# A new order for the opening of an encoder block on eight cores: four phases, token rows and halo apart, V weights later

**Profile.** How to read it: one execution, slowest core, us unless ns; L and a number is a source line. 1 busy time by engine, 2 the same in 40 slices (tenths; PEclk the granted TensorE clock), 3 DMA queues, 4 the chain that set the end, 5 groups by cost and what they waited for, 6 DMA issues and landing times.

```text
span 1141.9 us, 15721 instructions; the slowest of 8 cores (1135.9 to 1141.9 us)
## 1 busy us (share of the span) xinstructions
PE 1119.3 (98%) x5582; PEld 546.4 (48%) x5690; DVE 523.7 (46%) x750; ACT 266.6 (23%) x439; POOL 141.0 (12%) x257
## 2 busy tenths in 40 slices
PE   7989999999999999999999999999999999999997
PEld 3445555444444444444455555554444444444444
DVE  1835465322248434512467545642222763442356
ACT  1224323111114333100012343221111343330000
POOL 4302200000011010200120121000000101000000
PEclk9999999999999999999999999999999999999999
DMA  9986676355556674674367439555443717444412
GB/s 142 164 152 130 131 135 121 58 82 84 93 91 97 107 115 79 111 123 74 74 115 143 102 98 185 98 94 83 69 64 53 121 38 127 79 80 81 78 56 92
DMA packets 48219, 114.71 MB, mean 100 GB/s; under 512 B 20496, under 2 KB 20880, under 8 KB 47632
## 3 DMA queue, kind: packets, MB, share of 16 engines
q0 software_dynamic: 25056, 88.23, 47.9%
q1 hardware_dynamic: 23088, 25.48, 8.1%
HBM read 189.33 MB, written 8.39 MB: 173 GB/s over the span
## 4 chain that ended last, share of the span: by engine, by line
PE 93%; DMA 4%; POOL 1%; issue 1%; DVE 0%; ACT 0%; DVEq 0%; POOLq 0%; ACTq 0%
PE ps L264 93%; DMA ring<-wblk 2%; DMA regR<-xT 2%; POOL t L585 0%; POOL regR L150 0%; POOL ring L150 0%; ACT t L502 0%; DVE regQ L911 0%; DVE regQ L916 0%; DVE regQ L583 0%; DVEq L1007 0%; DVE st L930 0%; DVE regQ L928 0%; DVE st L932 0%; DVE t L588 0%
## 5 line engine op out<-in xcount | busy, mean ns | idle before, releaser
L264 PE MATMUL ps<-regR,ring 128*128 128x512 bf16 (+1 forms) x3267 | 651.1, 355 | 10.6 <-DMA regR<-xT 4.2
L264 PEld LDWEIGHTS ps<-regR,ring 128*128 128x128 bf16 x3328 | 318.9, 98 | 325.6 <-issue 15.1
L264 PE MATMUL ps<-ring,regP 128*128 128x512 bf16 (+1 forms) x1035 | 220.5, 372 | 1.5 <-DMA ring<-wblk 0.4
L150 POOL DMA_DIRECT2D ring<-wblk x144 | 77.1, 540 | 701.5 <-PE ps L264 696.7
L264 PEld LDWEIGHTS ps<-ring,regP 128*128 128x128 bf16 x1056 | 103.3, 98 | 118.7 <-issue 0.9
L264 PE MATMUL ps<-regP,ring 128*128 128x512 bf16 x628 | 143.1, 379 | 0.6
L878 DVE TENSOR_TENSOR regP<-t 128x512 bf16<-128x512 f32 x128 | 87.7, 692 | 116.5 <-ACT t L877 116.5
L755 DVE TENSOR_TENSOR t<-ps,t 128x512 f32<-128x512 f32 x64 | 44.1, 691 | 180.3 <-ACT t L753 180.0
L877 ACT ACTIVATE t<-ps 128x512 f32<-128x512 f32 x128 | 75.9, 597 | 136.0 <-PE ps L264 128.1
L264 PEld LDWEIGHTS ps<-regP,ring 128*128 128x128 bf16 x640 | 62.6, 98 | 75.5
L753 ACT ACTIVATE t<-ps,colv 128x512 f32<-128x512 f32 x64 | 43.8, 687 | 189.7 <-PE ps L264 189.7
(11 more groups left out here) (67 smaller groups left out, 483.9 us busy)
## 6 DMA issues: line engine op xcount, KB each, us to landing
ring<-wblk POOLq DMA_DIRECT2D x128, 512.0 KB, 7.6
bigW<-wbig POOLq DMA_DIRECT2D x4, 2048.0 KB, 21.8
regQ<-x SPq DMA_DIRECT2D x16, 512.0 KB, 5.6
y<-regQ SPq DMA_DIRECT2D x15, 512.0 KB, 2.6
ring<-wblk POOLq DMA_DIRECT2D x16, 384.0 KB, 8.7
regR<-xT POOLq DMA_DIRECT2D x16, 256.5 KB, 14.2
ring<-wfirst POOLq DMA_DIRECT2D x6, 256.0 KB, 16.0
t<-ln1g SPq DMA_DIRECT2D x2, 512.0 KB, 6.7
```

Of the source, the lines that this page charges most:

```text
L150: self.items.append(lambda e, out=out, in_=in_, sem=sem: e.dma_start(out=out, in_=in_, transpose=transpose).then_inc(sem, 16))
L264: return lambda e: e.matmul(out, lhsT=l, rhs=r, start=st, stop=sp_)
```

**Old kernel.**

| | us |
|---|---|
| median of 3 runs | 1142.12 |
| lowest and highest | 1141.73, 1142.21 |
| time of the profiled execution | 1143.57 |
| span of the profiled core (core 6, the slowest) | 1141.9 |
| spans of the eight cores | 1135.9 to 1141.9 |
| TensorE busy on that core | 1119.3 (98%) |
| VectorE, ScalarE, GpSimd busy | 523.7, 266.6, 141.0 |

**Reference program.**

```python
p = x @ w_in                     # [B_A | C_A | H_A | U_B | V_B | GATE_A | GATE_B]
a = b_a * conv3(c_a * h_a)       # width 1536: y[t] = w0*h[t-1] + w1*h[t] + w2*h[t+1]
bb = gelu(u_b) * (w_s @ LN(gelu(v_b)) + b_s)     # per chunk of 128 tokens, per head
mix = (sigmoid(gate_a) * (a @ w_pa) + sigmoid(gate_b) * (bb @ w_pb)) @ w_o
x1 = LN1(alpha * x + mix)
out = LN2(alpha * x1 + relu(x1 @ w_ff1)**2 @ w_ff2)
```

**Modification.**

- The opening has four phases in place of three: kc 0 and 1 of set 0, kc 0 to 3 of set 1, kc 2 to 7 of set 0, kc 4 to 7 of set 1. Both sets now copy partial sums out (`spill`) and add to them later (`collect`). Weights and token rows are issued in the order of these phases, in pieces of other sizes.
- Token rows are loaded with 1,024 columns. The halo tokens come in a tensor of their own for both super-tiles, and ScalarE puts them into columns 1024 and 1025 (`place_halo`).
- The scaling pass of the convolution (`conv_scale`) no longer waits for the halo columns in the opening and is issued ahead of the two tap passes (`conv_taps`). The B matrices are taken in the order of the groups, 0 to 3.
- V weights and `wsTb` are issued behind block 8; blocks 0 and 1 are released one B product earlier than before, 3 and 4 one later, and block 2 before block 5.
- In F2 the first token tile takes the last weight blocks one at a time, each with its own wait.

```diff
--- before.py
+++ after.py
...
-W_PIECES = (((0, 1), (1, 1), (2, 1), (3, 1), (4, 2), (6, 2)), ((0, 2), (2, 2), (4, 2), (6, 2)))
-SPLIT = 3
+W_PIECES = (tuple((k, 1) for k in range(8)), ((0, 1), (1, 1), (2, 1), (3, 1), (4, 2), (6, 2)))
...
-    xT_d = nc.dram_tensor("xT", [ST * 1024, TH], F32, kind="ExternalInput").ap()
+    xh_d = nc.dram_tensor("xhT", [128, ST * 16], F32, kind="ExternalInput").ap()
+    xT_d = nc.dram_tensor("xT", [ST * 1024, T], F32, kind="ExternalInput").ap()
...
-            DMA(pool, xT[:, k0:k0 + n, 0:TH], xT_d[r0:r0 + n * 128, :].rearrange("(p k) n -> p k n", k=n), xT_sem[c], writes=wr)
+            DMA(pool, xT[:, k0:k0 + n, 0:T], xT_d[r0:r0 + n * 128, :].rearrange("(p k) n -> p k n", k=n), xT_sem[c], writes=wr)
+
+        def place_halo(st):
+            OP(act, lambda e: e.activation(out=xT[:, :, T:TH], in_=xhf[:, st * 16:(st + 1) * 16].rearrange("p (k n) -> p k n", k=8), func=AF.Copy),
+               reads=[xhfB], writes=[xhB])
...
             issued.update((0, 1, 3, 4))
             sw = T4[4]
             DMA(sp, sw.t[:, 0:512], w0_d[0:128, :], sw.ld, writes=[sw.B])
-            for kind, *a in (("x", 0), ("w", 0, 1), ("x", 1), ("w", 0, 2), ("x", 2), ("w", 1, 0), ("w", 1, 1), ("x", 3),
-                             ("w", 1, 2), ("x", 4), ("x", 5), ("w", 1, 3), ("x", 6), ("x", 7), ("w", 0, 3), ("w", 0, 4), ("w", 0, 5)):
+            for kind, *a in (("x", 0), ("w", 0, 1), ("x", 1), ("w", 1, 0), ("w", 1, 1), ("x", 2), ("w", 1, 2), ("x", 3), ("w", 1, 3),
+                             ("w", 0, 2), ("w", 0, 3), ("x", 4), ("w", 0, 4), ("x", 5), ("w", 0, 5), ("x", 6), ("w", 0, 6), ("x", 7), ("w", 0, 7),
+                             ("w", 1, 4), ("w", 1, 5)):
                 if kind == "w":
                     load_w0(*a)
                 else:
...
+            DMA(sp, xhf[:], xh_d, sem_xh, writes=[xhfB])
             DMA(sp, colv[:], cv_d, sem_cv, writes=[colvB])
+            place_halo(0)
...
-            issue(5)
-            for i in (2, 6, 7):
+            for i in (2, 5, 6, 7):
...
+
+        def load_v():
             load_big(0)
             DMA(pool, wsTb[:], wsT_d.rearrange("p (h i) -> p h i", h=8), sem_ws, writes=[wsTbB])
...
-        def conv(ca, hc, cv):
+        def conv_scale(ca, hc, cv, n=3):
+            OP(act, lambda e: e.activation(out=cv.t[:, 0:1024], in_=hc.t[:, 1:1025], func=AF.Identity, scale=colv[:, CV_CW1 + ca:CV_CW1 + ca + 1]),
+               reads=hc.H[0:n] + [hc.B, colvB], writes=[cv.B])
+
+        def conv_edge(hc):
             OP(act, lambda e: e.activation(out=hc.t[:, 0:1], in_=hc.t[:, 1026:1027], func=AF.Copy),
                reads=[hc.H[2]], writes=[hc.H[3]])
-            OP(act, lambda e: e.activation(out=cv.t[:, 0:1024], in_=hc.t[:, 1:1025], func=AF.Identity, scale=colv[:, CV_CW1 + ca:CV_CW1 + ca + 1]),
-               reads=hc.H[0:3] + [hc.B, colvB], writes=[cv.B])
+
+        def conv(ca, hc, cv):
+            conv_edge(hc)
+            conv_scale(ca, hc, cv)
+            conv_taps(ca, hc, cv)
+
+        def conv_taps(ca, hc, cv):
...
+
+            def spill(s, gi):
+                j, half, kind = groups[gi]
+                if kind:
+                    i = 4 * s + 2 * j + half
+                    OP(dve, lambda e: e.tensor_copy(out=par[i], in_=ps[:, gi, :]), reads=[bankB[gi]], writes=[parB[i]])
+                else:
+                    hc = hcs[2 * s + j]
+                    OP(act, lambda e: e.activation(out=hc.t[:, 1 + half * 512:513 + half * 512], in_=ps[:, gi, :], func=AF.Copy), reads=[bankB[gi]], writes=[hc.H[half]])
+
+            def collect(s, gi):
+                j, half, kind = groups[gi]
+                i = 4 * s + 2 * j + half
+                hc = hcs[2 * s + j]
+                c = hc.t[:, 1 + half * 512:513 + half * 512]
+                if kind:
+                    OP(dve, lambda e: e.tensor_tensor(out=par[i], in0=ps[:, gi, :], in1=par[i], op=ALU.add), reads=[bankB[gi], parB[i]], writes=[parB[i]])
+                    OP(pool, lambda e: e.tensor_tensor(out=c, in0=c, in1=par[i], op=ALU.mult), reads=[parB[i], hc.H[half]], writes=[hc.H[half]])
+                else:
+                    OP(dve, lambda e: e.tensor_tensor(out=c, in0=ps[:, gi, :], in1=c, op=ALU.add), reads=[bankB[gi], hc.H[half]], writes=[hc.H[half]])
             groups = [(j, half, kind) for j in range(2) for half in range(2) for kind in range(2)]
 
             def part(s, gi, kcs, first, last):
...
-            for kc in range(SPLIT - 1):
+            def rank1(s, kc, wp, first, last):
                 fns = []
                 for gi in range(8):
-                    fns += part(0, gi, [kc], 0, SPLIT - 1)
-                PEG(fns, reads=[w0B[0][kc], xTB[kc]], writes=bankB)
+                    fns += part(s, gi, [kc], first, last)
+                PEG(fns, reads=[w0B[s][wp], xTB[kc]], writes=bankB)
+
+            rank1(0, 0, 0, 0, 1)
             for gi in range(8):
-                PEG(part(0, gi, [SPLIT - 1], 0, SPLIT - 1), reads=[w0B[0][SPLIT - 1], xTB[SPLIT - 1]], writes=[bankB[gi]])
-                if gi % 2 == 0:
-                    OP(act, lambda e, gi=gi: e.activation(out=par[gi], in_=ps[:, gi, :], func=AF.Copy), reads=[bankB[gi]], writes=[parB[gi]])
+                PEG(part(0, gi, [1], 0, 1), reads=[w0B[0][1], xTB[1]], writes=[bankB[gi]])
+                spill(0, gi)
+            for gi in range(8):
+                PEG(part(1, gi, [0], 0, 3), reads=[w0B[1][0], xTB[0]], writes=[bankB[gi]])
+            for kc in (1, 2):
+                rank1(1, kc, kc, 0, 3)
+            for gi in range(8):
+                PEG(part(1, gi, [3], 0, 3), reads=[w0B[1][3], xTB[3]], writes=[bankB[gi]])
+                spill(1, gi)
+            for gi in range(8):
+                PEG(part(0, gi, [2], 2, 7), reads=[w0B[0][2], xTB[2]], writes=[bankB[gi]])
+            for kc in (3, 4, 5, 6):
+                rank1(0, kc, kc, 2, 7)
+            for gi in (2, 3, 0, 1, 4, 5, 6, 7):
+                PEG(part(0, gi, [7], 2, 7), reads=[w0B[0][7], xTB[7]], writes=[bankB[gi]])
+                collect(0, gi)
+            for gi in (2, 3, 0, 1):
+                PEG(part(1, gi, [4, 5], 4, 7), reads=[w0B[1][4]] + xTB[4:6], writes=[bankB[gi]])
+            extra = halos(0, 2)
+            for gi in (2, 3, 4, 5, 6, 7, 0, 1):
+                fns = part(1, gi, [4, 5, 6, 7][0 if gi >= 4 else 2:], 4, 7)
+                if gi in (7, 0, 1):
+                    PEG(weave(fns, extra), reads=w0B[1][4:] + w0B[0] + [xhB] + xTB, writes=[bankB[gi], bankB[2]])
                 else:
...
+                    PEG(fns, reads=w0B[1][4:] + xTB[4:], writes=[bankB[gi]])
+                collect(1, gi)
+            conv_scale(0, hcs[0], cvs[0], 2)
+            conv_scale(1, hcs[1], cvs[1], 2)
+            halo_out(0, 2, hcs[0])
+            conv_edge(hcs[0])
             WBs = [blk(2), blk(5)]
-            banks = [0, 1, 4, 5, 6, 7, 0, 1]
-            order = [(ca, half) for ca in (2, 3, 0, 1) for half in range(2)]
-            conv(3, hcs[3], cvs[3])
-            for n, (ca, half) in enumerate(order):
+            banks = [3, 4, 5, 0, 3, 4, 6, 7]
+            for n in range(8):
+                ca, half = n // 2, n % 2
                 s, j = ca // 2, ca % 2
                 hs = slice(half * 512, (half + 1) * 512)
                 bbk = banks[n]
                 WBB, WB = WBs[s]
                 fns = [mm(ps[:, bbk, :], WB[:, kc, j * 128:(j + 1) * 128], xT[:, kc, hs], kc == 0, kc == 7) for kc in range(8)]
-                if n < 2:
-                    PEG(weave(fns, halos(n, 2 + n)), reads=[WBB] + w0B[0] + xTB, writes=[bankB[bbk], bankB[2 + n]])
-                    halo_out(n, 2 + n, hcs[n])
+                if n < 3:
+                    hca = n + 1
+                    bx = (2, 1, 2)[n]
+                    PEG(weave(fns, halos(hca, bx)), reads=[WBB, xhB] + w0B[hca // 2] + xTB, writes=[bankB[bbk], bankB[bx]])
+                    halo_out(hca, bx, hcs[hca])
+                    conv_edge(hcs[hca])
+                    if n < 2:
+                        conv_scale((3, 2)[n], hcs[(3, 2)[n]], cvs[(3, 2)[n]], 2)
                 else:
                     PEG(fns, reads=[WBB] + xTB, writes=[bankB[bbk]])
+                if n == 0:
+                    conv_taps(0, hcs[0], cvs[0])
                 b_out(ca, half, bbk, cvs[ca])
...
+                if half and ca < 3:
+                    conv_taps(ca + 1, hcs[ca + 1], cvs[ca + 1])
+                if n in (0, 2):
+                    for slot in ((0, 1), (3, 4))[n // 2]:
                         _merge(slotB[slot].r, (pe.sem, pe.cnt))
-                    for i in (0, 1, 3, 4):
+                    for i in ((0, 1), (3, 4))[n // 2]:
                         release(i)
+                        if i == 0:
+                            load_v()
                 if n == 3:
-                    release(5)
-            release(2)
+                    release(2)
+            release(5)
...
-            cur[0] = 2
+            cur[0] = 5
...
```

(31 more changed lines are left out.)

**Outcome.** About level: a run takes 0.27% less time than it did.

The kernel after the change takes 1138.76 us (median of 9 runs; the kernel before, measured beside it, 1141.86). The ratio is 0.9973 with a 95% interval of 0.9963 to 0.9983, so it is faster by about 3.1 us. The profiled execution took 1138.78 us, and its slowest core, core 3, has a span of 1137.2 us; the eight spans are 1133.7 to 1137.2 us.

A forecast was written before the change was run, and what follows sets the result against it. The prediction took the opening as a contest between loads and TensorE, with DMA engines full until about 70 us. Its sum, -4.2 - 1 + 0.5 + 1 = -3.7 us, gave 1138.4 us, range 1134.5 to 1142.5.

The forecast's parts named there:

- The wait for the weight block goes: Opening, TensorE at 62.6 to 65.6 us: the first freed block passes the V weights, saving 3.0 + 1.2 = 4.2 us.
- The four phases and the rows of 1,024 columns come to nothing: Opening: 1 us of the 4.2 us token-row wait regained, against 1 us for eight more PSUM passes and bank changes.
- a move of a few columns: Token rows in the opening: separate halos were said only to move a few columns, with no term in the sum.
- The V weights land just about late: After the opening: V weights land near 66 to 70 us, about when first multiplied; 0.5 us cost.
- The added passes bring VectorE behind: Opening, strongest way to slower: eight more passes stall TensorE 5.5 us at a lower clock, about 1145 us; slower 0.12.
- The last product's start block by block: Last product: starting block by block can win at most 0.4 us beyond the block wait; not in the sum.

**Why the time came out as predicted, and the sum did not.**

The predicted time, 1138.4 us, is within 0.4 us of the measured 1138.76, but so close only by luck: two terms of the sum were wrong and made up for each other.

The main cause of the gain is the queue of loads, in two parts that need each other. The opening (the first four groups, up to their last block release) ends 2.1 us earlier in the mean of the cores (54.79 against 56.85 us), and the V weights no longer stand between it and the next weight block, the B matrix of groups 4 and 5. So TensorE keeps what it won and is rid of the old wait as well, which gives 1.3 us: the stretch from the end of the opening to the first V statistics falls from 22.52 to 21.19 us and is the same on all cores. With everything of the change but the move of the V weights, the opening was as short (55.11 us), yet the stretch grew to 24.18 us and the kernel was if anything slower than before (ratio 1.0011, interval 1.0001 to 1.0021): the block was issued 4.4 us earlier and landed only 0.5 us earlier, since the 2 MB of V weights ahead of it set its landing.

- **The wait for the weight block goes, worth 4.2 us.** The mechanism was right, the size was that of one core. On the core read in the trace before, it was a wait of 3.0 us and a lower clock behind it, and the stretch was 25.8 us, where it is 21.2 on every core after the change. The other seven waited 0 to 1.4 us, and the mean gain is 1.3 us. Each execution has another slowest core, so a term read from one core is not a term of the median. On top of the shorter opening the move is worth 4.3 us (ratio 1.0011 without it, 0.9973 with it), but only because TensorE, come earlier, would have waited 2.4 us in the mean; the sum knew no such dependence.
- **The four phases and the rows of 1,024 columns come to nothing, a gain of 1 us against a cost of 1 us.** This step failed on both sides. The cost did not come (see below), and the gain was larger: the opening won 2.1 us, or 1.7 with all kernels of either opening taken together, and TensorE's waits for token rows and first weights fell from 4.7 to 2.6 us in the mean. The larger part came with what the prediction set aside as a move of a few columns: with the rows and the separate halo alone the opening ended at 55.64 us and the ratio was 0.9989; with the rows put back to 1,026 columns in the whole change it ended at 56.31 us and the ratio was 0.9989 too. The queue ran a little faster with the shorter rows (the last weight piece landed 21.7 us after issue against 23.1). The packets took the same time, 211 ns in the mean, but the DMA engines were fuller (share 1.09 against 1.01 from 15 to 30 us). Why rows of 4,104 bytes leave them less full than rows of 4,096 stays open.
- **The V weights land just about late, 0.5 us.** They were in time: 21.19 us between the marks on all eight cores.
- **The added passes bring VectorE behind, 5.5 us in the worst case.** They do not. VectorE is busy 9.55 of the 10 us from 50 to 60 us, and TensorE waits for the added passes only 0.2 us in the mean, and 0.4 us at the halo columns.
- **The last product's start block by block, 0.4 us at most.** From the first V statistics to the end a core takes 1059.33 us before and 1059.52 after: nothing.

The real risk was not named. Moving the V weights alone made the kernel slower by 0.74% (1149.59 us). Behind the first freed block they can be issued only once a slot is free, and until then the DMA engines run dry (on the slowest core a share of 0.01 from 45 to 50 us). All that is queued later comes later, and the last in the queue was a block that groups 6 and 7 need: on that core it landed at 92.06 us, and TensorE waited 7.0 us for it. The change avoids this in two places that look like bookkeeping. It frees the first slots earlier (the first block is issued at 41.9 us in the mean, against 46.1 with the V weights moved alone; some 1.6 us of that is the shorter opening), and it issues that block ahead of another. With the first slots freed two products later the ratio was 1.0038, and with the block issued last again it was 1.0019. Even so hardly anything is left over: after the change the block landed 0.2 and 0.3 us late on two cores.

The Trainium skill's page "DMA: Bandwidth & Descriptors", section "Two DMAs through the same engine are not ordered", says that within one queue of one DMA engine descriptors start in order. The traces agree as far as they go: in the two runs in which that block was issued last it landed 25 to 34 us after its issue, behind all that was queued before it, and on every core of every run the loads of GpSimd's queue up to the first V statistics landed in the order of their issue. The Trainium skill's page "DMA: Bandwidth & Descriptors", section "Specifications", gives about 358 GB/s as one core's limit for memory traffic. From 20 to 30 us after the change the trace counts 172 GB/s of bfloat16 written, which, by my estimate, is 344 GB/s of float32 read, close under that figure. In this stretch the new order moved the loads about and did not make them faster: 172 GB/s in the mean of the cores after the change, and 174 with the rows of 1,024 columns alone, in the old order.

**What to carry to other kernels.**

Where the loads are the bottleneck, an earlier request hardly brings a block earlier (here 0.5 us for 4.4); less ahead of it in the queue does. A large load may be moved behind a small one if the queue does not run dry meanwhile, so look at when the slot of the small one comes free, and follow the last load in the queue to who needs it: the price of an empty queue at 45 us was paid at 85 us. Read a wait on all cores before it is priced, since the slowest core of one profile is one draw.

**What the runs showed of the hardware.**

- Token rows of 1,024 float32 columns with the two halo columns loaded apart, against rows of 1,026: the bytes differ by 0.2%, and the last weight piece queued among them landed 1.4 us (of 23.1) and 1.6 us (of 21.3) earlier. In the first 40 us the DMA engines moved 153.7 to 154.3 GB/s in the five kernels with the short rows and 150.5 to 151.0 in the three with the long ones, with packets that took about the same time.
- A wait of 5.8 us of TensorE was followed by a granted clock of 0.50, the 1.2 GHz level, in the next 5 us window; a wait of 2.7 us by a window at 0.66. Another wait of 2.7 us, on core 1 with everything but the move of the V weights, was followed by no fall.
